# Two single-expert rounds at the end of a mixture-of-experts layer, with row arrays of their own

## The chip, the core and the metric

The kernel runs on one core of a Trainium2 chip. The metric is the device time of one execution in microseconds (us). The engines are TensorE (PE in the rows, its weight loads PEld), VectorE (DVE), ScalarE (ACT), GpSimd (POOL) and SyncE (SP), which issues most DMA transfers. All DMA queues of the core share 16 DMA engines.

## The reference

One layer of a hybrid decoder in float32, for 512 tokens of width 1024: a state-space group and a differential attention group side by side, cross-attention over 256 memory tokens, and a mixture of experts, with a final RMSNorm. Everything up to the router is the same before and after the change. What the change touches is this part:

```
scores  = sigmoid(t @ w_router)                    # 512 x 64
eidx    = top 8 of 64 experts per token (from the best 4 of 8 groups)
gw      = scores[eidx] / sum * 2.5
y[t, k] = (silu(t @ w_gate[e]) * (t @ w_up[e])) @ w_down[e] * gw[t, k]     # e = eidx[t, k]
routed  = sum over k of y[t, k]
h       = h + routed + shared(t)
out     = rmsnorm(h) * g_final
```

Each expert has 3 MB of weights (gate and up 1024x256 each, down 256x1024), so 192 MB are read for all 64. There are 4096 pairs of a token and an expert.

## The kernel before

**Rounds.** The experts are worked off in 44 rounds of 128 token slots. A round of kind F holds one expert with up to 128 tokens, H two experts with up to 64 each, and a T group is three rounds that hold four experts with up to 96 tokens. Which expert stands where is chosen at run time by the rank of its token count; the string `GROUPS` fixes the order of the kinds. The first four rounds are F and hold experts 0 to 3. In this document experts are numbered by their place in the string (0 to 63).

**A round on the engines.** POOL gathers the round's token rows from DRAM by an indirect DMA (four rounds ahead). In the slot of round r, TensorE computes gate and up of round r (`round_gate_up`, line 1063), turns the tokens of round r + 1, computes the down product of round r - 1 (`round_down`, line 1079) and turns the hidden values of round r. After the last slot the down product of round 43 is left. ACT and DVE move the result to SBUF (`down_out`), and POOL scatters the rows by another indirect DMA (`round_scatter`, line 2099) to `expert_rows` (`yr`) in DRAM, where each of the 4096 pairs has a row of 4 KB.

**Weights.** Six buffers hold the weights of one expert each: expert x stands in buffer x % 6. Buffers 0 to 3 are `ring`, buffer 4 is `dw`, buffer 5 is parts of `z` and `act_t`. SP issues the loads of experts 6 to 63 in the order of this loop, one queue for all:

```
for r in range(NR + 1):
    gate_up_free = [x for x in range(NBUF, NE) if LAST_ROUND[x - NBUF] == r]
    down_free = [x for x in range(NBUF, NE) if LAST_ROUND[x - NBUF] == r - 1]
    if gate_up_free: sp.wait_ge(e_gu, r + 1)
    for x in gate_up_free: load_gate_up(sp, expert_at(x), x % NBUF)
    if down_free: sp.wait_ge(e_y, r)
    for x in down_free: load_down(sp, expert_at(x), x % NBUF)
```

Experts 0 to 3 are loaded earlier; those of 4 and 5 stand at the head of this queue (gate and up of both, then down of both).

**Skipped passes.** Behind the rounds stand four passes for inputs with an expert of more than 128 tokens, or too many large experts. Each engine reads a count from SBUF and branches over each pass (`needs_pass`, line 490). With this input all four are skipped on all five engines.

**The end.** POOL waits for all scatters, passes its four branches and raises `s_rows`. SP then loads `expert_rows` in eight pieces of 2 MB (half a token tile: 128 tokens, 4 of their 8 rows), through six buffers in `ring`, and behind the second piece the final gain vector `gf`, spread to 128 partitions. VectorE first waits for `gf` (`s_rt`), then for each piece adds the left 512 columns of its four rows to `h` (three additions, `sum_half`, line 1458), while TensorE adds up the right 512 columns in a PSUM bank by products with the identity (line 1152). After each second piece VectorE adds the bank to `h`, ACT computes the sum of squares (line 1440) and the root, and `finish` scales the tile (line 2013), which SP stores.

Of the kernel before, what the change touches and what calls it, by code (L numbers as in the profile page):

```python
# [24 lines left out]
F32 = mybir.dt.float32  # L25
# [3 lines left out]
P = 128  # L29
D = 1024  # L30
S = 512
NT = S // P
# [29 lines left out]
C_ID, C_ONE, C_CAUSAL, C_FREQ, C_SLOT, C_BEFORE, C_FOLD, C_KEY = 0, 128, 192, 320, 352, 356, 420, 484  # L62
NCONST = 485
QW, NQ = 32, 4
FIXED, FULL, THREE = 4, 8, 24
NBUF = 6

GROUPS = "FFFF" + "HFTHHFTHHFTHFHFTHHFTHHFTHHFH"  # L70
UNITS, RANK_AT = [], []


# [41 lines left out]
def shape_constants():  # L115

    c = np.zeros((P, NCONST), np.float32)
    c[:, C_ID:C_ID + P] = np.eye(P)
    c[:, C_ONE:C_ONE + NE] = 1.0
    q, k = np.arange(P)[:, None], np.arange(P)[None, :]  # L120
    c[:, C_CAUSAL:C_CAUSAL + P] = np.where(k <= q, 0.0, -BIG)
    c[:, C_FREQ:C_FREQ + DQ // 2] = 10000.0 ** (-np.arange(0, DQ, 2) / DQ)
    for i in range(NT):
        c[:, C_SLOT + i] = S * TOPK + 1 - TOPK * (P * i + np.arange(P))
    a, b = np.arange(NG)[:, None], np.arange(NG)[None, :]
    c[:, C_BEFORE:C_BEFORE + NG * NG] = (b < a).astype(np.float32).ravel()
# [10 lines left out]
    return np.concatenate([c, late], axis=1)  # L137
# [11 lines left out]
def hybrid_layer(nc, t, consts, out):  # L149
# [5 lines left out]
    def sem(name):  # L155
        return ctx.enter_context(nc.semaphore(name))
# [35 lines left out]
    K = 256  # L192
# [51 lines left out]
    TGW = D + NE  # L244
    tg = nc.dram_tensor("tokens_gates", (S, TGW), F32, kind="Internal").ap()
    yr = nc.dram_tensor("expert_rows", (S * TOPK, D), F32, kind="Internal").ap()
    tvd = nc.dram_tensor("slot_values", (NE, S), F32, kind="Internal").ap()


# [163 lines left out]
    e_yea = sem("e_down_evac_act")  # L413
    e_yev = sem("e_down_evac_dve")
    s_rows = sem("all_rows_scattered")
    s_yl = [sem(f"rows_loaded{i}") for i in range(6)]
    s_red = sem("half_rows_summed")
    s_prs = sem("half_rows_summed_pe")
# [53 lines left out]
    yo = [view(z, (8 + b * 4) * K, D) for b in range(2)]  # L472

    gf = z[:, 0:D]
    half_rows = [view(ringf, b * 4 * D, 4, D) for b in range(6)]
    sq_junk = view(act_t, 0, NT, D)

    def ring_wgu(j):
# [15 lines left out]
    def scattered(e, j):  # L494

        if isinstance(e, int):
            return 16 * (e // 2)
        return (e - j) * 8 + 16 * (j // 2)

    def gathered(e, j):  # L500

# [12 lines left out]
    def load_expert(sp, e, j):  # L514
        load_gate_up(sp, e, j)
        load_down(sp, e, j)


    @block.sync
    def _(sp):  # L520
# [109 lines left out]
        for p in range(PASSES):  # L630
            with needs_pass(sp, p):
                if p == 0:
                    sp.wait_ge(e_y, NR)
                    sp.wait_ge(e_gu, NR)
                    sp.dma_start(tv[0:NE, :], tvd).then_inc(s_tg, 16)
                with sp.Fori(0, NE // 4) as it:
                    for j in range(4):
                        sp.wait_ge(e_y, it * 4 + (NR + NE * p - 3 + j))
                        load_expert(sp, it * 4 + j, j)

        sp.wait_ge(s_rows, 1)
# [15 lines left out]
    def _(pe):  # L657
# [488 lines left out]
                pe.wait_ge(s_tab, p + 2)  # L1146
                one_pass(p)

        for n in range(2 * NT):
            pe.wait_ge(s_yl[n % 6], 16 * (n // 6 + 1))  # L1150
            for k in range(TOPK // 2):
                ins = pe.matmul(ps[:, n // 2, :], ident, half_rows[n % 6][:, k, 512:D],  # L1152
                                start=(n % 2 == 0 and k == 0), stop=(n % 2 == 1 and k == TOPK // 2 - 1))
            ins.then_inc(s_prs, 1)


# [1 line left out]
    def _(act):  # L1158
# [277 lines left out]
                one_pass(p)  # L1436

        for i in range(NT):
            act.wait_ge(s_red, 2 * i + 2)
# [5 lines left out]
    def _(dve):  # L1445
# [450 lines left out]
        def addresses(p):  # L1896

            dve.wait_ge(s_srf, p + 1)
            if p == 0:
                dve.tensor_copy(ecol, ps[:, 0, NE:NE + NR])  # L1900
                dve.tensor_copy(eid[:], ps[0:1, 0, 2 * NE:3 * NE])
            else:
                dve.wait_ge(s_idx, 2 * (NR + NE * (p - 1)))
# [88 lines left out]


        steps[0], chain[0] = 0, s_dvt
        def sum_half(n):

            i, buf = n // 2, half_rows[n % 6]
            dve.wait_ge(s_yl[n % 6], 16 * (n // 6 + 1))
            link(add(buf[:, 0:2, 0:512], buf[:, 0:2, 0:512], buf[:, 2:4, 0:512]))
            link(add(buf[:, 0, 0:512], buf[:, 0, 0:512], buf[:, 1, 0:512]))  # L2000
            if n % 2:
                dve.wait_ge(s_red, n)
            ins = add(h[:, i, 0:512], h[:, i, 0:512], buf[:, 0, 0:512])
            if n % 2:
                dve.wait_ge(s_prs, n + 1)
                ins = add(h[:, i, 512:D], h[:, i, 512:D], ps[:, i, :])
            ins.then_inc(s_red, 1)

        def finish(i):

# [6 lines left out]
        for n in range(2 * NT):  # L2017
# [7 lines left out]
    def _(pool):  # L2025
# [40 lines left out]
        def expert(e, j, col, tail=False):  # L2066

            if not tail:
                pool.wait_ge(e_xtr, e + 1)
                pool.wait_ge(e_gc, e + 1)  # L2070
                gather(j, col + 4, e * 2 + 5)
            pool.wait_ge(e_yea, e + 1)
            pool.wait_ge(e_yev, e + 1)

            index_of(4 + j % 2, 1, col, e * 2 + (5 - j if tail else 6))
# [26 lines left out]
        def all_scattered(n):  # L2102

            for b in range(2):
                pool.wait_ge(y_out[b], 8 * n)

        def one_pass(p):
            base = NR + NE * p
            pool.wait_ge(e_xtr, base)
            pool.wait_ge(e_gc, base)  # L2110
            for b in range(4):
                gather(b, b, 2 * base + 1 + b)
# [31 lines left out]
        pool.wait_ge(s_cnti, 1)  # L2144
        for p in range(PASSES):
            with needs_pass(pool, p):
                pool.wait_ge(s_tab, p + 2)
                one_pass(p)
        pool.sem_inc(s_rows, 1)

    ctx.close()

# [17 lines left out]
```

## Time and profile before

| | |
|---|---|
| median of 3 runs | 1252.87 us (1252.67 to 1253.21) |
| the profiled execution | 1253.46 us, its span 1251.7 us |
| busy in the span | PE 1103.7 us (88%), DVE 396.3 (32%), ACT 220.9 (18%), POOL 147.0 (12%) |
| last product of the rounds ends | 1180.15 us |
| first load of expert rows issued | 1196.14 us |
| mean granted clock of TensorE | 0.948 |

Times in the rows are microseconds from the start of the span. Matmuls are pipelined, so the busy time of PE is not its peak. The profile names for each idle time the event that ended it; "issue" is a wait for which it shows none.

### The profile page before, as it was taken

The numbers are of one execution on the slowest core, as the hardware profiler recorded it, in microseconds if no ns is written. First come the engines' busy times: TensorE is split into PE (matmuls) and PEld (weight loads), VectorE is DVE, ScalarE is ACT, GpSimd is POOL, SyncE is SP. The second block draws the span as 40 slices with busy tenths as digits, with TensorE's granted clock in tenths as the row PEclk, the third lists the DMA queues.
The fourth block names the chain that finished last, engine by engine and source line by source line (L and its number), as shares of the span: only waits on it lengthen the run. The fifth ranks groups of instructions, "written<-read, shape, count | busy, mean of one in ns | idle before, by whom it ended". The sixth has DMA issues, their size and how long they took to land. (4 is left out here: it accounts for less than half of the span.)

```text
span 1251.7 us, 13295 instructions
## 1 busy us (share of the span) xinstructions
PE 1103.7 (88%) x5027; PEld 529.4 (42%) x5027; DVE 396.3 (32%) x927; ACT 220.9 (18%) x481; POOL 147.0 (12%) x194
## 2 busy tenths in 40 slices
PE   5999798887899969997999999997999889989635
PEld 3444586654444454443454343332433333423212
DVE  1684565353211030049421221211212111211127
ACT  3121422344102031031011111111111111111101
POOL 3000005020000000000212212121121112111100
PEclk8999898988899998999999999998999889989979
DMA  6225322310135410332499999999999999999277
GB/s 198 68 69 133 64 102 43 135 68 2 66 133 202 168 34 0 101 133 109 167 405 396 408 418 421 421 421 402 421 419 411 404 407 372 421 376 384 84 306 317
DMA packets 75820, 300.69 MB, mean 240 GB/s; under 512 B 20725, under 2 KB 24090, under 8 KB 50138
## 3 DMA queue, kind: packets, MB, share of 16 engines
q1 hardware_dynamic: 63066, 265.01, 54.6%
q0 software_dynamic: 12672, 34.62, 7.1%
q8 instruction: 47, 0.77, 0.3%
q14 instruction: 35, 0.29, 0.1%
HBM read 282.03 MB, written 27.53 MB: 247 GB/s over the span
## 5 line engine op out<-in xcount | busy, mean ns | idle before, releaser
L1063 PE MATMUL ps<-ring,z 128*32 128x512 f32 (+2 forms) x1056 | 271.2, 597 | 2.2 <-DVE z L1949 1.2
L681 PE MATMUL ps<-dw,act_t 128*128 128x512 f32 x576 | 253.1, 601 | 4.6 <-issue 3.7
L681 PEld LDWEIGHTS ps<-dw,act_t 128*128 128x128 f32 x576 | 110.6, 193 | 143.7 <-issue 142.6
L1079 PE MATMUL ps<-ring,act_t 128*64 128x512 f32 (+2 forms) x528 | 145.7, 642 | 17.0 <-issue 14.0
L1063 PEld LDWEIGHTS ps<-ring,z 128*32 128x32 f32 (+2 forms) x1056 | 88.3, 134 | 115.0 <-issue 112.9
L1063 PE MATMUL ps<-z 128*32 128x512 f32 (+1 forms) x272 | 80.4, 605 | 6.3 <-issue 6.3
L1063 PE MATMUL ps<-dw,z 128*32 128x512 f32 (+2 forms) x272 | 77.7, 594 | 0.0
L1924 DVE COPY z<-ps 128x512 f32<-128x512 f32 x44 | 30.4, 691 | 138.8 <-PE ps L1079 138.8
L1079 PEld LDWEIGHTS ps<-ring,act_t 128*64 128x64 f32 (+2 forms) x528 | 43.9, 140 | 71.3 <-issue 67.4
L1403 ACT ACTIVATE tok<-ps 128x256 f32<-128x256 f32 x44 | 16.9, 383 | 308.9 <-PE ps L1063 308.9
L2055 POOL COPY ixb<-tabs 128x1 uint32<-128x1 uint32 x88 | 16.6, 188 | 412.4 <-DVE z L1924 394.2
L1959 DVE SCALAR_TENSOR_TENSOR act_t<-tok,gcb,ps 128x256 f32<-128x256 f32 x22 | 10.6, 480 | 158.1 <-ACT tok L1403 158.1
L1152 PE MATMUL ps<-ring,cst 128*128 128x512 f32 x64 | 30.8, 629 | 32.9 <-DMA ring<-expert_rows 32.9
L1959 DVE SCALAR_TENSOR_TENSOR tok<-tok,gcb,ps 128x256 f32<-128x256 f32 x22 | 10.6, 481 | 149.9 <-ACT tok L1403 149.9
L681 PE MATMUL ps<-act_t,dw 128*128 128x512 f32 x128 | 55.2, 593 | 0.9 <-ACT act_t L1187 0.9
L1399 ACT ACTIVATE z<-ps 128x512 f32<-128x512 f32 x44 | 26.3, 597 | 162.4 <-PE ps L1079 162.4
L1458 DVE TENSOR_TENSOR h<-h,ps 128x512 f32<-128x512 f32 x28 | 19.0, 686 | 104.9 <-PE ps L681 101.0
L2099 POOL DMA_INDIRECT expert_rows<-z,ixb x44 | 44.7, 1015 | 36.4 <-POOL ixb L2055 36.4
L1079 PE MATMUL ps<-act_t 128*32 128x512 f32 (+1 forms) x136 | 42.6, 659 | 5.7 <-issue 5.7
L1045 PEld LDWEIGHTS ps<-cst,tok 128*128 128x128 f32 x264 | 32.7, 193 | 23.7 <-issue 23.7
L1079 PE MATMUL ps<-dw,act_t 128*32 128x512 f32 (+2 forms) x136 | 40.1, 597 | 0.8 <-DMA dw<-in_w_down 0.8
L1063 PEld LDWEIGHTS ps<-z 128*32 128x32 f32 (+1 forms) x272 | 23.1, 123 | 41.3 <-issue 40.6
(304 smaller groups left out, 1222.3 us busy)
## 6 DMA issues: line engine op xcount, KB each, us to landing
ring<-in_w_gate SPq DMA_DIRECT2D x44, 1024.0 KB, 15.3
ring<-in_w_up SPq DMA_DIRECT2D x44, 1024.0 KB, 29.3
ring<-in_w_down SPq DMA_DIRECT2D x44, 1024.0 KB, 27.8
ring<-expert_rows SPq DMA_DIRECT2D x8, 2048.0 KB, 22.0
dw<-in_w_gate SPq DMA_DIRECT2D x10, 1024.0 KB
dw<-in_w_up SPq DMA_DIRECT2D x10, 1024.0 KB
z<-in_w_gate SPq DMA_DIRECT2D x10, 1024.0 KB, 15.5
z<-in_w_up SPq DMA_DIRECT2D x10, 1024.0 KB, 28.3
```

The source lines that it names most:

```text
L681: ins = pe.matmul(ps[0:m, bank0 + j, 0:n], lhs(w, q * 4 + c4, c4, j), rhs(w, q * 4 + c4, c4, j), start=(q == 0 and c4 == 0), stop=(q == le ...
L1045: ins = pe.transpose(ps[:, c // 4, (c % 4) * P:(c % 4 + 1) * P], xg[r % 4][:, c:D:NC_D], ident)
L1063: ins = pe.matmul(ps[rows, 2 + r % 2, :], xtt[r % 2][:, c, rows], ring_wgu(x % NBUF)[:, :, c, :], start=(c == 0), stop=(c == NC_D - 1))
L1079: ins = pe.matmul(ps[rows, 5 + n, :], htt[r % 2][:, c, rows], ring_wd(x % NBUF)[:, c, n * 512:(n + 1) * 512], start=(c == 0), stop=(c == 1))
L1152: ins = pe.matmul(ps[:, n // 2, :], ident, half_rows[n % 6][:, k, 512:D], start=(n % 2 == 0 and k == 0), stop=(n % 2 == 1 and k == TOPK // ...
L1399: act.activation(yo[j % 2][:, 0:512], ps[:, 5, :], ACT.Copy).then_inc(e_yea, 1)
L1403: act.activation(slu[r % 2], ps[:, 2 + r % 2, 0:DE], ACT.Silu).then_inc(e_si, 1)
L1458: return dve.tensor_tensor(o, a, b, ALU.add)
L1924: dve.tensor_copy(yo[j % 2][:, 512:D], ps[:, 6, :]).then_inc(e_yev, 1)
L1959: dve.scalar_tensor_tensor(out=hid[r % 2], in0=slu[r % 2], scalar=gcb[:, r % 4:r % 4 + 1], in1=ps[:, 2 + r % 2, DE:2 * DE], op0=ALU.mult, ...
L2055: pool.tensor_copy(ixb[:, b:b + 1], tabs[:, which, col:col + 1] if isinstance(col, int) else tabs[:, which, bass.ds(col, 1)]).then_inc(s_p ...
L2099: pool.indirect_dma_start(yr, bass.IndirectOffsetOnAxis(ap=ixb[:, b:b + 1], axis=0), yo[r % 2], None, bounds_check=last_row, oob_is_err=Fa ...
```

## The change

The order of the kinds becomes `HTHFHTHFHHTHFFHTHFHTHFHHTHFF` behind the first four F, so the last two rounds (42 and 43) are F. Their results are scattered by token into two new arrays of 512x1024 (`late_rows`), which POOL fills with zeros early in the kernel; their rows in `expert_rows` are filled with zeros too, between the gathers of rounds 2 and 3. SP no longer waits for `s_rows` outside of the passes: it waits for the scatters of 42 rounds, then loads six row pieces into buffers that are free while rounds 42 and 43 run (three in `ring`, one in `dw`, one in `z`, one more in `ring`), then `gf`, then the two late arrays into buffers of pieces that have been summed, then the last two row pieces. The sums go over ten pieces, the three first tiles are completed after the eighth.

```diff
-GROUPS = "FFFF" + "HFTHHFTHHFTHFHFTHHFTHHFTHHFH"
+GROUPS = "FFFF" + "HTHFHTHFHHTHFFHTHFHTHFHHTHFF"
...
-    half_rows = [view(ringf, b * 4 * D, 4, D) for b in range(6)]
+    half_rows = [view(ringf, 0, 4, D), view(ringf, 4 * D, 4, D), view(ringf, 8 * D, 4, D), view(dwf, 0, 4, D),
+                 view(z, 16 * K, 4, D), view(ringf, 12 * D, 4, D), view(ringf, 16 * D, 4, D), view(ringf, 20 * D, 4, D)]
+    PIECES = [("rows", n, n) for n in range(6)] + [("late", b, b) for b in range(LATE)] + [("rows", 6, 6), ("rows", 7, 7)]
+    buffer_free = {0: (42, 42), 5: (43, 42), 6: (44, 43), 8: (44, 44)}
...
-        sp.wait_ge(s_rows, 1)
+                sp.wait_ge(s_rows, p + 1)
...
-        for n in range(2 * NT):
-            if n >= 6:
-                sp.wait_ge(s_red, n - 5)
-                sp.wait_ge(s_prs, n - 5)
-            sp.dma_start(half_rows[n % 6], yrv[n // 2, n % 2]).then_inc(s_yl[n % 6], 16)
-            if n == 1:
+        for b in range(2):
+            sp.wait_ge(y_out[b], 8 * NR - 16)
+        for n, (kind, src, buf) in enumerate(PIECES):
+            if n in buffer_free:
+                sp.wait_ge(e_gu, buffer_free[n][0])
+                sp.wait_ge(e_y, buffer_free[n][1])
+            if kind == "rows":
+                sp.dma_start(half_rows[buf], yrv[src // 2, src % 2]).then_inc(s_yl[n % 6], 16)
+            else:
+                if src == 0:
+                    sp.wait_ge(s_late, SCATTERED)
+                sp.wait_ge(s_red, buf + 1)
+                sp.wait_ge(s_prs, buf + 1)
+                sp.dma_start(half_rows[buf], late_rows[src].rearrange("(i p) d -> p i d", p=P)).then_inc(s_yl[n % 6], 16)
+            if n == 5:
                 sp.dma_start(gf, t["g_final"].rearrange("(o d) -> o d", o=1).to_broadcast([P, D])).then_inc(s_rt, 16)
...
+        for n, (kind, src, buf) in enumerate(PIECES):
             pe.wait_ge(s_yl[n % 6], 16 * (n // 6 + 1))
             for k in range(TOPK // 2):
+                i = src // 2 if kind == "rows" else k
+                if kind == "rows":
+                    start, stop = src % 2 == 0 and k == 0 and i < NT - 1, src == 2 * NT - 1 and k == TOPK // 2 - 1
+                else:
+                    start, stop = src == 0 and i == NT - 1, src == LATE - 1 and i < NT - 1
+                ins = pe.matmul(ps[:, i, :], ident, half_rows[buf][:, k, 512:D], start=start, stop=stop)
...
+        def sum_piece(n, kind, src, buf):
+            rows = half_rows[buf]
             dve.wait_ge(s_yl[n % 6], 16 * (n // 6 + 1))
+            if kind == "late":
+                dve.wait_ge(s_red, summed[0])
+                in_turn(add(h[:, :, 0:512], h[:, :, 0:512], rows[:, :, 0:512]))
+                return
+            i = src // 2
+            link(add(rows[:, 0:2, 0:512], rows[:, 0:2, 0:512], rows[:, 2:4, 0:512]))
+            link(add(rows[:, 0, 0:512], rows[:, 0, 0:512], rows[:, 1, 0:512]))
+            if summed[0]:
+                dve.wait_ge(s_red, summed[0])
+            in_turn(add(h[:, i, 0:512], h[:, i, 0:512], rows[:, 0, 0:512]))
...
         dve.wait_ge(s_rt, 16 * 5)
-        for n in range(2 * NT):
-            sum_half(n)
-            if n and n % 2 == 0:
-                finish(n // 2 - 1)
+        for n, piece in enumerate(PIECES):
+            sum_piece(n, *piece)
+            if n == 7:
+                for i in range(NT - 1):
+                    add_banks(i, n + 1)
+            if n >= 7:
+                finish(n - 7)
+        add_banks(NT - 1, len(PIECES))
         finish(NT - 1)
...
+        def zero_late_rows():
+            for b in range(LATE):
+                pool.dma_start(late_rows[b].rearrange("(i p) d -> p i d", p=P),
+                               consts[:, NCONST + NLATE:NCONST + NLATE + D].unsqueeze(1).to_broadcast([P, NT, D])
+                               ).then_inc(s_late, 16)
+        zero_late_rows()
...
-        for r in range(2, 4):
-            round_gather(r)
+        round_gather(2)
+        for r in range(NR - LATE, NR):
+            zero_late_slots(r)
+        pool.wait_ge(s_late, WRITTEN_EARLY)
+        round_gather(3)
         for r in range(NR):
             if r + 4 < NR:
                 pool.wait_ge(e_xtr, r + 1)
                 pool.wait_ge(e_gc, r + 1)
                 round_gather(r + 4)
-            round_scatter(r)
-        all_scattered(NR)
+            if r < NR - LATE:
+                round_scatter(r)
+            else:
+                late_scatter(r)
```

`add_banks(i, n)` waits until TensorE has summed n pieces and adds bank i to the right half of `h`. `zero_late_slots` is a scatter of zeros to `expert_rows`; `late_scatter` is `round_scatter` with the token number as the row and `late_rows` as the target. ACT's wait ahead of each square counts the new order. The passes, when they run, zero the late arrays again; with this input they don't run.

## Rows read from the trace of the kernel before

**Rows 1.** The page: GB/s in 40 slices of 31.3 us; the software queue's packets, MB, share.

```profile
GB/s 198 68 69 133 64 102 43 135 68 2 66 133 202 168 34 0 101 133 109 167 405 396 408 418 421 421 421 402 421 419 411 404 407 372 421 376 384 84 306 317
...
q0 software_dynamic: 12672, 34.62, 7.1%
```

**Rows 2.** Stretches: length, busy PE, PEld, DVE, ACT, POOL; granted clock, DMA share, GB/s.

```profile
266.00:274.00 8.00, 8.00 (x26) 5.28 (x25) 2.70 (x5) 0.57 (x2) 0.00 (x0) 0.63 0.00 0
...
854.00:1110.00 256.00, 235.69 (x1298) 91.80 (x1302) 49.48 (x114) 29.97 (x57) 46.25 (x76) 0.96 1.00 408
...
1170.00:1196.10 26.10, 9.11 (x34) 3.38 (x30) 2.20 (x4) 1.58 (x3) 2.32 (x4) 0.75 0.10 30
...
1196.10:1240.20 44.10, 27.14 (x56) 10.73 (x56) 25.87 (x45) 5.34 (x10) 0.00 (x0) 0.87 0.98 405
```

**Rows 3.** Timeline of PE, the expert stage: products that began after a wait for weights.

```profile
835.43 3.70 PE L1079 MATMUL ps<-ring,act_t 128*128 128x512 f32 x8 [1.91 <-DMA ring<-in_w_down]
...
918.36 3.65 PE L1079 MATMUL ps<-ring,act_t 128*64 128x512 f32 x16 [2.29 <-issue]
...
976.62 1.09 PE L1063 MATMUL ps<-z 128*64 128x512 f32 x1 [6.08 <-issue]
...
1028.28 6.02 PE L1079 MATMUL ps<-ring,act_t 128*32 128x512 f32 x32 [5.22 <-issue]
...
1109.79 1.07 PE L1079 MATMUL ps<-act_t 128*32 128x512 f32 x3 [5.67 <-issue]
```

**Rows 4.** Timeline of PE: round 43's gate and up product, and its down product.

```profile
1164.51 7.09 PE L1063 MATMUL ps<-ring,z 128*64 128x512 f32 x32
...
1176.50 3.65 PE L1079 MATMUL ps<-ring,act_t 128*64 128x512 f32 x16 [1.05 <-DVE act_t L1966]
```

**Rows 5.** Line 490, the skipped branches: ns min/median/max, first and last start.

```profile
L490 SPq TENSOR_LOAD <-ti x4: 271/272/277, 1153.5 to 1156.1; - x4
...
L490 PEldq TENSOR_LOAD <-ti x4: 300/312/488, 1176.6 to 1191.6; - x4
...
L490 PEldq COMPARE_BRANCH  x4: 3876/4298/4394, 1177.4 to 1192.2; - x4
...
L490 DVEq TENSOR_LOAD <-ti x4: 304/306/546, 1180.2 to 1187.6; - x4
```

**Rows 6.** Timeline of POOL: the scatters of rounds 41 and 43.

```profile
1166.00 0.98 POOL L2099 DMA_INDIRECT expert_rows<-z,ixb  x1 [0.80 <-POOL ixb L2055]
...
1182.00 0.98 POOL L2099 DMA_INDIRECT expert_rows<-z,ixb  x1 [0.80 <-POOL ixb L2055]
```

**Rows 7.** Line 2099, all 44 scatters: us from issue to landing.

```profile
DMA to landing us min/median/max: 4.3/8.6/9.9
```

**Rows 8.** Timeline of the end, all engines.

```profile
1196.14 0.82 SPq L647 DMA_DIRECT2D ring<-expert_rows  x2
...
1204.12 8.64 PE L1152 MATMUL ps<-ring,cst 128*128 128x512 f32 x16 [23.97 <-DMA ring<-expert_rows]
...
1210.68 1.95 DVE L1458 TENSOR_TENSOR ring<-ring 128x1024 f32<-128x1024 f32 x2 [29.80 <-DMA z<-in_g_final]
...
1213.27 1.94 DVE L1458 TENSOR_TENSOR ring<-ring 128x1024 f32<-128x1024 f32 x2
...
1217.74 1.28 ACT L1178 ACT_TABLE_LOAD   x1
...
1240.23 3.70 PE L1152 MATMUL ps<-ring,cst 128*128 128x512 f32 x8 [1.19 <-DMA ring<-expert_rows]
...
1243.97 0.69 DVE L1458 TENSOR_TENSOR h<-h,ps 128x512 f32<-128x512 f32 x1 [0.74 <-PE ps L1152]
...
1245.87 0.15 DVE L1465 TENSOR_SCALAR st<-st 128x1 f32<-128x1 f32 x1 [1.22 <-ACT act_t L1440]
...
1247.32 1.29 DVE L2013 SCALAR_TENSOR_TENSOR h<-h,st,z 128x1024 f32<-128x1024 f32 x1
```

More of the change, by code:

```diff
@@ L64 @@
 QW, NQ = 32, 4
+LATE = 2
 FIXED, FULL, THREE = 4, 8, 24
 NBUF = 6
-GROUPS = "FFFF" + "HFTHHFTHHFTHFHFTHHFTHHFTHHFH"
+GROUPS = "FFFF" + "HTHFHTHFHHTHFFHTHFHTHFHHTHFF"
 UNITS, RANK_AT = [], []
@@ L136, in shape_constants @@
     late[0:NE, L_EXP:L_EXP + QW] = e[:, None]
-    return np.concatenate([c, late], axis=1)
+    return np.concatenate([c, late, np.zeros((P, D), np.float32)], axis=1)
 INPUTS = ["x", "mem", "positions", "g_mix", "w_in", "a_re", "a_im", "log_dt", "b_re", "b_im", "c_re", "c_im",
@@ L246, in hybrid_layer @@
     yr = nc.dram_tensor("expert_rows", (S * TOPK, D), F32, kind="Internal").ap()
+    late_rows = [nc.dram_tensor(f"late_rows{b}", (S, D), F32, kind="Internal").ap() for b in range(LATE)]
     tvd = nc.dram_tensor("slot_values", (NE, S), F32, kind="Internal").ap()
@@ L415, in hybrid_layer @@
     s_rows = sem("all_rows_scattered")
+    s_late = sem("late_rows_written")
     s_yl = [sem(f"rows_loaded{i}") for i in range(6)]
@@ L496, in scattered @@
         if isinstance(e, int):
-            return 16 * (e // 2)
-        return (e - j) * 8 + 16 * (j // 2)
+            return 16 * (e // 2) - (16 if e >= NR else 0)
+        return (e - j) * 8 + 16 * (j // 2) - 16
     def gathered(e, j):
@@ L516, in load_expert @@
         load_down(sp, e, j)
+    WRITTEN_EARLY = 32 * LATE
+    SCATTERED = WRITTEN_EARLY + 16 * LATE
     @block.sync
@@ L1147, in _ @@
                 one_pass(p)
-        for n in range(2 * NT):
+        for n, (kind, src, buf) in enumerate(PIECES):
             pe.wait_ge(s_yl[n % 6], 16 * (n // 6 + 1))
             for k in range(TOPK // 2):
-                ins = pe.matmul(ps[:, n // 2, :], ident, half_rows[n % 6][:, k, 512:D],
-                                start=(n % 2 == 0 and k == 0), stop=(n % 2 == 1 and k == TOPK // 2 - 1))
+                i = src // 2 if kind == "rows" else k
[4 more added lines that the diff above has]
+                ins = pe.matmul(ps[:, i, :], ident, half_rows[buf][:, k, 512:D], start=start, stop=stop)
             ins.then_inc(s_prs, 1)
@@ L1438, in _ @@
         for i in range(NT):
-            act.wait_ge(s_red, 2 * i + 2)
+            act.wait_ge(s_red, len(PIECES) - 2 + i + 1 if i < NT - 1 else len(PIECES) + NT)
             act.activation(sq_junk[:, i, :], h[:, i, :], ACT.Square, accum_out=st[:, i:i + 1]).then_inc(s_sq, 1)
@@ L1902, in addresses @@
             else:
-                dve.wait_ge(s_idx, 2 * (NR + NE * (p - 1)))
+                dve.wait_ge(s_idx, LATE + 2 * (NR + NE * (p - 1)))
             n = NE if p else NR
@@ L1994, in _, with in_turn, add_banks @@
         steps[0], chain[0] = 0, s_dvt
-        def sum_half(n):
-            i, buf = n // 2, half_rows[n % 6]
-            dve.wait_ge(s_yl[n % 6], 16 * (n // 6 + 1))
[L1999 to L2007, printed above, removed]
+        summed = [0]
+        def in_turn(ins):
+            summed[0] += 1
+            ins.then_inc(s_red, 1)
+        def sum_piece(n, kind, src, buf):
+            rows = half_rows[buf]
+            dve.wait_ge(s_yl[n % 6], 16 * (n // 6 + 1))
+            if kind == "late":
[8 more added lines that the diff above has]
+            in_turn(add(h[:, i, 0:512], h[:, i, 0:512], rows[:, 0, 0:512]))
+        def add_banks(i, n):
+            dve.wait_ge(s_prs, n)
+            in_turn(add(h[:, i, 512:D], h[:, i, 512:D], ps[:, i, :]))
         def finish(i):
@@ L2016, in _ @@
         dve.wait_ge(s_rt, 16 * 5)
-        for n in range(2 * NT):
-            sum_half(n)
-            if n and n % 2 == 0:
-                finish(n // 2 - 1)
+        for n, piece in enumerate(PIECES):
[6 more added lines that the diff above has]
+        add_banks(NT - 1, len(PIECES))
         finish(NT - 1)
@@ L2070, in expert @@
                 pool.wait_ge(e_gc, e + 1)
-                gather(j, col + 4, e * 2 + 5)
+                gather(j, col + 4, e * 2 + (LATE + 5))
             pool.wait_ge(e_yea, e + 1)
             pool.wait_ge(e_yev, e + 1)
-            index_of(4 + j % 2, 1, col, e * 2 + (5 - j if tail else 6))
+            index_of(4 + j % 2, 1, col, e * 2 + LATE + (5 - j if tail else 6))
             pool.indirect_dma_start(yr, bass.IndirectOffsetOnAxis(ap=ixb[:, 4 + j % 2:5 + j % 2], axis=0), yo[j % 2],
@@ L2104, in all_scattered, with zero_late_slots, late_scatter @@
             for b in range(2):
-                pool.wait_ge(y_out[b], 8 * n)
+                pool.wait_ge(y_out[b], 8 * n - 16)
+            pool.wait_ge(s_late, SCATTERED)
+        def zero_late_slots(r):
+            used[0] += 1
+            b = 4 + r % 2
+            round_index(b, 1, r, used[0])
+            pool.indirect_dma_start(yr, bass.IndirectOffsetOnAxis(ap=ixb[:, b:b + 1], axis=0), xg[3][:, 0:D],
+                                    None, bounds_check=last_row, oob_is_err=False).then_inc(s_late, 16)
+        def late_scatter(r):
+            pool.wait_ge(e_yea, r + 1)
+            pool.wait_ge(e_yev, r + 1)
+            used[0] += 1
+            b = 4 + r % 2
+            round_index(b, 0, r, used[0])
+            pool.indirect_dma_start(late_rows[r - NR + LATE], bass.IndirectOffsetOnAxis(ap=ixb[:, b:b + 1], axis=0),
+                                    yo[r % 2], None, bounds_check=last_token, oob_is_err=False).then_inc(s_late, 16)
         def one_pass(p):
@@ L2111, in one_pass @@
             for b in range(4):
-                gather(b, b, 2 * base + 1 + b)
+                gather(b, b, 2 * base + LATE + 1 + b)
             for j in range(4):
@@ L2146, in _ @@
             with needs_pass(pool, p):
+                if p == 0:
+                    all_scattered(NR)
+                    zero_late_rows()
+                    pool.wait_ge(s_late, SCATTERED + 16 * LATE)
                 pool.wait_ge(s_tab, p + 2)
                 one_pass(p)
-        pool.sem_inc(s_rows, 1)
+                pool.sem_inc(s_rows, 1)
     ctx.close()
@@ L2164 @@
     arrays["in_consts"] = shape_constants()
-    consts = nc.dram_tensor("in_consts", (P, NCONST + NLATE), F32, kind="ExternalInput").ap()
+    consts = nc.dram_tensor("in_consts", (P, NCONST + NLATE + D), F32, kind="ExternalInput").ap()
     out = nc.dram_tensor("out_0", (1, S, D), F32, kind="ExternalOutput").ap()
```

## The prediction

> **What bounds the kernel now.** I read the slices of the page first, then stretches, then TensorE's waits in the expert stage, then the end in order of time. The slices show a DMA system at 400 to 420 GB/s from about 610 us on, one slice at 84 GB/s, and a last burst [rows 1]. That hole is what the change is aimed at: from 1170 to 1196 us the DMA engines are 10% busy, and then 16 MB of expert rows are read in 44 us [rows 2]. In the expert stage two limits lie close together. TensorE needs 12.0 us a round (round 43's gate and up product starts at 1164.51, the last down product ends at 1176.50 + 3.65 = 1180.15, which is 15.64 later, one round and the last down) [rows 4], but it also stops for weights; five of these stops, up to 6.1 us long, are shown [rows 3], and the granted clock of that stretch is 0.96 where 1.00 is 2.4 GHz [rows 2].
>
> Those stops give the rate at which weights arrive. I wrote out SP's load order from the group string and counted megabytes (gate and up of an expert 2, down 1; the first four experts not counted). The awaited load ends at megabyte 69 (down of expert 24), 96 (down of 33), 115 (gate and up of 42), 132 (down of 45) and 159 (down of 54); the waits end at 835.43, 918.36, 976.62, 1028.28 and 1109.79 us [rows 3]. That is 3.07, 3.07, 3.04 and 3.02 us a megabyte: the loads, not TensorE, set the pace up to 1109.79, at 408 GB/s in all [rows 2]. After that TensorE sets it to the end of round 43, which I call E (1180.15).
>
> After E: the last scatter is issued at 1182.00 [rows 6], POOL passes its four skipped branches, SP issues the first rows at 1196.14, and the end is 71.55 us after E (1251.7).
>
> **The change, part by part.**
>
> *The order of rounds.* Nothing is added to TensorE, but megabytes move. In the new string the 159th megabyte ends gate and up of expert 57, which round 38 opens with; before, it was a down that was used while round 38 ended. So after the same megabyte there are now six rounds and the last down left, where there were five and two downs: E' = 1109.8 + 5 x 12.0 + 15.64 = 1185.4 at least, if the loads run as before. A later load presses harder: down of expert 58 is megabyte 171, wanted 8.1 us into round 40. At 3.04 us a megabyte it lands 12 x 3.04 = 36.5 us later, at 1146.3. But no gathers are issued for rounds that don't exist, and gathers are about half of the 34.62 MB of the software queue [rows 1], some 0.39 MB of 4.93 MB a round, which brings a megabyte to 2.80 us and the landing to 1143.4. From there 43.5 us remain (3.9 of round 40, rounds 41 and 42, 15.64): E' is 1186.9 to 1189.8. I take 1187.5, **+7.3 us**. Bounds: 0, if the other order wastes less earlier; +9.7, by the steady rate.
>
> *Zeroing.* 4 MB of zeros are written on POOL's queue after the GELU, about where DMA is idle (share 0.00 from 266 to 274) [rows 2]; cost 0, at most 4 x 2.5 = 10 us if the next weight blocks had been wanted at once, which nothing there shows. The zeroing of the last two rounds' slots adds two scatters, about 0.7 MB, to a queue that is already full: 0 to 2.1 us, I take 0.5. It also puts round 3's gather, and the gathers behind it on POOL, some 4 us of issuing and one scatter's landing (4.3 to 9.9 us [rows 7]) later; more than two rounds of TensorE work (24 us) cover that. Without this cover it would cost the excess, one or two us.
>
> *The early rows.* Round 41's scatter was issued at 1166.00, E - 14.15 [rows 6], and lands at the earliest 4.3 us later [rows 7]. SP's own branches take 3.3 us and are long over [rows 5]. So SP issues rows 0 to 5 at about E' - 9.7, 25.7 us earlier against the end of the rounds than before (1196.14 is E + 16.0). This is the gain, and here is what stands in its way.
>
> First, VectorE waits for the final gain vector before its first sum, and this load now stands behind six pieces instead of two. Before, it landed 1210.68 - 1196.14 = 14.5 us after the first issue, with 4 MB ahead [rows 8]. A megabyte of rows takes 2.49 us (first piece there at 1204.12, eighth at 1240.23: 14.5 MB in 36.1 us) [rows 8]. Eight more MB and 0.8 MB of late scatters add 21.9: the vector lands at G = E' - 9.7 + 36.4 = **E' + 26.7**.
>
> Second, TensorE's sequencer needs four skipped branches of 4.3 us (plus 0.6 to read the count), from 1176.6 to about 1196.5, E + 16.3 [rows 5]. This was hidden behind the wait for rows and is no longer: its first piece starts at E' + 16.3.
>
> *The sums at the end.* VectorE spends 1213.27 - 1210.68 = 2.59 us on a piece [rows 8]: six take it to G + 15.5. The two late arrays are one addition of 128x2048 each; no row has that shape. A 512 takes 0.69 and a 1024 with a 512 takes 1.95, so a 1024 takes 1.26 [rows 8]; the bounds are 1.26 and four of 512 (2.76), and I take 2.3, the 1024 and twice the step of 0.57 from 512 to 1024: G + 20.1 = E' + 46.8. TensorE, from E' + 16.3, needs 8.64 for the first two pieces out of a pause, and 3.43 for each further one when it need not wait: six pieces to E' + 38.7. SP may load the first late array only when piece 0 is summed (G + 2.6 = E' + 29.3), it lands 8.0 us later (1196.14 to 1204.12), the second 5.0 after it, at E' + 42.3, and TensorE has eight pieces at E' + 46.0. So both engines meet at E' + 46 to 47, and removing either wait alone would gain nothing. Rows 6 and 7, queued on SP behind the late arrays, land at E' + 47.3 and E' + 52.2, before they are used.
>
> Then VectorE has a serial tail: three bank additions (2.1), the first tile's finish behind a square (1.2) and a table load (1.28), ready at E' + 52.5; a sum 2.6, a finish 2.74 (1245.87 to 1248.61), again both, and the last bank addition 0.7: E' + 63.9. From that addition's end to the end of the span it was 7.0 us (1244.66 to 1251.7) and stays so: E' + 70.9, against E + 71.55. The tail, for all its earlier loads, gains **0.65 us**.
>
> Sum: 7.3 + 0.5 - 0.65 = +7.1 on the profiled span of 1251.7, so about 1258.8; that execution took 1253.46 in all, 0.6 above the median 1252.87. On the median: **1260.0 us**.
>
> *A rule beside it.* The rows show TensorE standing 4.3 us at each skipped branch [rows 5]. The Trainium skill, "Runtime: NRT & Kernel Launch", section "Instruction fetch mechanics", says that a taken branch out of the small fetched window forces a DMA fetch of the target before the engine goes on; the trace agrees by its 4.3 us, and the page has no price under load. The skill's "DMA: Bandwidth & Descriptors", section "Queues, rings and completion order", says that a DMA engine takes turns between its queues packet by packet, by which such a fetch would wait little behind the rows and rival one would cost next to nothing.
>
> **The rivals.**
>
> *One: the branches get slower (0.20).* Before, they ran while DMA was 10% busy [rows 2]; now 12 MB of rows are in flight. A scatter lands in 4.3 us at the least and 8.6 in the median of the loaded stage [rows 7]. If a branch doubled likewise, TensorE would start 17 us later and have eight pieces at E' + 63: about 1276; half of that gives 1268. Against it: the branch is not a scatter.
>
> *Two: the order is neutral (0.16).* If earlier stops shrink by as much as the end loses, E' = E, and the tail's 0.65 leaves 1252 to 1253.
>
> *Three, the other side: the loads run fuller (0.12).* The stage moves 408 GB/s, while the rows at the end come at 2.49 us a megabyte, 421 GB/s. If the new order kept the queue always full, at 2.95 instead of 3.04 us a megabyte, megabyte 171 would come 15 us earlier, E' would be about 1173 and the time 1245. It decides from 3.00 us a megabyte on, where E' falls to 1180.6. For it: the queue does dip below 400 GB/s after some stops [rows 1]. Against it: four intervals agree within 0.05 us.
>
> **How the numbers follow.** The forecast (a later E, a tail that gains nothing) has 0.52, and by its bounds gives 1255.5 to 1265. Below 0.2% (2.5 us) I call it the same, which is about what a measurement can tell. Slower: 0.52 + 0.20 = 0.72; same 0.16; faster 0.12. The range reaches down through rival two and up to half of rival one: 1252 to 1270.
>
> **What would show it.** Last down product near 1187 and stops in rounds 38 to 41; first rows issued about 10 us before it; VectorE's first sum only when the gain vector lands, some 27 us after it; TensorE's first piece 16 us after it, with branches of 4.3 us; VectorE without a pause from its bank additions on, and 71 us from the last down to the end. Wrong it would be by an E' at or before 1180, or by sums that begin within 10 us of E'.

## The result, and the profile after

The changed kernel takes 1269.34 us (median of 4 runs, 1265.83 to 1269.98); the kernel before took 1252.77 us on the same chip (median of 4, 1252.42 to 1253.21). The ratio is 1.0139, with a 95% interval of 1.0111 to 1.0166: slower by 16.6 us where 7.1 was forecast. The profiled execution took 1269.25 us, its span is 1267.5 us.

The page of the kernel after: GB/s in 40 slices (31.7 us each), and the software queue.

```profile
GB/s 195 67 73 126 64 100 42 133 155 78 34 186 146 185 15 27 104 100 108 258 396 406 413 422 421 421 417 412 417 404 405 407 416 404 409 415 214 349 266 167
...
q0 software_dynamic: 14016, 39.53, 8.1%
```

Against [rows 1] the deep hole near the end (84 GB/s) is gone, and what stands in its place is a broad dip: 214, 349, 266, 167. The software queue moved 4.91 MB more, 4.2 MB of which are the zeros of the late arrays; the other 0.7 MB are the zeroed slots.

Stretches of the kernel after, columns as in [rows 2].

```profile
266.00:274.00 8.00, 5.04 (x16) 2.95 (x17) 4.88 (x6) 0.53 (x2) 4.20 (x3) 0.79 0.47 159
854.00:1110.00 256.00, 232.18 (x1256) 92.25 (x1256) 49.49 (x114) 29.97 (x57) 47.44 (x78) 0.96 1.00 409
...
1188.00:1214.00 26.00, 0.00 (x0) 0.00 (x0) 0.69 (x1) 0.60 (x1) 1.16 (x2) 0.55 0.94 376
1214.00:1244.00 30.00, 29.85 (x66) 13.20 (x67) 20.05 (x21) 0.00 (x0) 0.00 (x0) 0.94 0.71 287
```

The early rows did what they were to do: from 1188 to 1214 us, behind the last product, the DMA engines are 94% busy, where before they were 10% busy from 1170 to 1196 [rows 2]. But TensorE computes nothing in these 26 us, and VectorE 0.69 us.

The timeline of the end of the kernel after, answering to [rows 8] and [rows 4]; its first line is the last stop for weights, answering to [rows 3].

```profile
1109.75 9.88 PE L1081 MATMUL ps<-ring,z 128*32 128x512 f32 x64 [4.73 <-issue]
...
1174.26 0.98 POOL L2146 DMA_INDIRECT expert_rows<-z,ixb  x1 [0.80 <-POOL ixb L2102]
1176.98 1.30 SPq L659 DMA_DIRECT2D ring<-expert_rows  x3
...
1184.31 3.67 PE L1097 MATMUL ps<-ring,act_t 128*128 128x512 f32 x8 [0.93 <-DVE act_t L1988]
...
1214.15 12.38 PE L1175 MATMUL ps<-ring,cst 128*128 128x512 f32 x24 [26.17 <-issue]
...
1218.82 1.95 DVE L1480 TENSOR_TENSOR ring<-ring 128x1024 f32<-128x1024 f32 x2 [30.11 <-DMA z<-in_g_final]
...
1221.65 2.82 SPq L665 DMA_DIRECT2D ring<-late_rows  x2
...
1243.74 1.88 DVE L1480 TENSOR_TENSOR h<-h,ps 128x512 f32<-128x512 f32 x3 [4.52 <-PE ps L1175]
```

The last down product of the rounds ends at E' = 1184.31 + 3.67 = 1187.98. SP issues the first rows 11.0 us before that. TensorE starts on its first piece 26.2 us behind E', and "issue" beside it says that the profile shows no semaphore that released it: the fifth of the six early pieces, issued at 1179.00, had landed 31.2 us later, at 1210.2, so TensorE was not waiting for its first one. VectorE starts 30.8 us behind E', released by the gain vector. Up to 1243.74 VectorE stands again, 4.52 us, and now for TensorE's banks; from there the end is 23.8 us away. From 1214 to 1244 us TensorE is busy for 29.85 of 30 us, so the late arrays did not hold it.

The skipped branches of the kernel after (ns min/median/max, first and last start), answering to [rows 5].

```profile
L496 PEldq COMPARE_BRANCH  x4: 6475/6626/6874, 1185.2 to 1207.6; - x4
...
L496 DVEq TENSOR_LOAD <-ti x4: 304/332/548, 1188.0 to 1200.3; - x4
```

TensorE's four branches take 6.6 us each instead of 4.3. VectorE's records give the same by their spacing: four counts are read from 1188.0 to 1200.3, 4.1 us apart, where it was 2.5 (1180.2 to 1187.6) [rows 5].

The chain that ended last in the kernel after (start, length, what) ties this together.

```profile
1184.31 3.67 PE ps L1097 x8
1187.98 26.17 issue
1214.15 29.57 PE ps L1175 x64
1243.71 0.02 issue
1243.74 0.70 DVE h L1480
```

I split each span in three: up to round 0 (the start of its silu on ACT), the expert stage from there to E, and the tail from E to the end of the span. Before: 620.64 + 559.51 + 71.55 = 1251.7. After: 621.09 + 566.89 + 79.52 = 1267.5. So the stage lost 7.4 us and the tail 8.0. For the tail a gain of 0.65 was forecast, so it holds 8.6 us of the miss, which is 8.7 on the spans (15.8 against 7.1).

The first part differs by up to ten us between profiles: it ends at 611.7 to 621.1 in the five kernels with late arrays and at 616.8 to 622.1 in the seven without, so writing the 4 MB of zeros shows no cost there. The stage repeats better: within 0.6 us among the five profiles with all of the change, within 0.8 among the three with the old order. So the experiments below are compared by stage and tail of their profiles beside the ratio of their medians.

### The profile page after: what moved, and what is told of

Same layout as the page of the kernel before. It is cut to its first block, busy times and chain, and to the rows that moved or that the text cites. A ratio compares the mean times of both kernels' runs of the same rounds, so it can differ in the third digit from the quotient of the medians.

```text
span 1267.5 us, 13347 instructions
## 1 busy us (share of the span) xinstructions
PE 1112.5 (88%) x5043; PEld 535.4 (42%) x5043; DVE 402.9 (32%) x929; ACT 220.7 (17%) x481; POOL 150.9 (12%) x200
## 4 chain that ended last, share of the span: by engine, by line
PE 74%; DVE 7%; DMA 6%; issue 5%; SPq 4%; ACT 3%; POOL 0%; DVEq 0%; POOLq 0%
PE ps L699 24%; PE ps L1081 20%; PE ps L1097 10%; PE ps L1063 3%; DMA dw<-in_w_down 3%; SPq L514 3%; PE ps L823 2%; PE ps L1175 2%; PE ps L836 2%; PE ps L975 1%; PE ps L1043 1%; PE ps L951 1%; PE ps L1105 1%; SPq L518 1%; DMA expert_rows<-tok,ixb 1%
## 5 line engine op out<-in xcount | busy, mean ns | idle before, releaser
L1081 PE MATMUL ps<-ring,z 128*32 128x512 f32 (+2 forms) x1120 | 252.0, 629 | 23.0 <-issue 21.8
L1097 PE MATMUL ps<-ring,act_t 128*32 128x512 f32 (+2 forms) x560 | 123.5, 596 | 3.2 <-DMA dw<-in_w_down 2.2
L1081 PE MATMUL ps<-dw,z 128*64 128x512 f32 (+1 forms) x224 | 101.0, 604 | 7.1 <-issue 7.1
L1081 PE MATMUL ps<-z 128*64 128x512 f32 (+1 forms) x256 | 86.9, 603 | 0.0
L1425 ACT ACTIVATE tok<-ps 128x256 f32<-128x256 f32 x44 | 16.9, 383 | 342.2 <-PE ps L1081 342.2
L1097 PEld LDWEIGHTS ps<-ring,act_t 128*32 128x32 f32 (+2 forms) x560 | 39.4, 132 | 62.1 <-issue 57.3
L1480 DVE TENSOR_TENSOR h<-h,ps 128x512 f32<-128x512 f32 x28 | 18.8, 685 | 107.9 <-PE ps L699 101.0
L1175 PE MATMUL ps<-ring,cst 128*128 128x512 f32 x64 | 29.7, 625 | 26.2 <-issue 26.2
L1097 PE MATMUL ps<-dw,act_t 128*64 128x512 f32 (+1 forms) x112 | 50.9, 597 | 0.5 <-issue 0.5
L1081 PEld LDWEIGHTS ps<-dw,z 128*64 128x64 f32 (+1 forms) x224 | 28.3, 131 | 40.6 <-issue 40.0
L1097 PE MATMUL ps<-act_t 128*64 128x512 f32 (+1 forms) x128 | 43.7, 597 | 0.0
## 6 DMA issues: line engine op xcount, KB each, us to landing
ring<-in_w_up SPq DMA_DIRECT2D x44, 1024.0 KB, 30.8
```

Of the source, the lines that this page charges most:

```text
L1081: ins = pe.matmul(ps[rows, 2 + r % 2, :], xtt[r % 2][:, c, rows], ring_wgu(x % NBUF)[:, :, c, :], start=(c == 0), stop=(c == NC_D - 1))
L1097: ins = pe.matmul(ps[rows, 5 + n, :], htt[r % 2][:, c, rows], ring_wd(x % NBUF)[:, c, n * 512:(n + 1) * 512], start=(c == 0), stop=(c == 1))
L1175: ins = pe.matmul(ps[:, i, :], ident, half_rows[buf][:, k, 512:D], start=start, stop=stop)
```

## The experiments

The theory after the result: the tail is longer because the branches run while the rows load, and for no other reason; the stage is longer by the order and by the zeros. Rivals: the gain vector sets the tail; the late arrays do; the stage's loss is the order alone.

**The order alone.** The kernel before with the new string, nothing else.

```diff
-GROUPS = "FFFF" + "HFTHHFTHHFTHFHFTHHFTHHFTHHFH"
+GROUPS = "FFFF" + "HTHFHTHFHHTHFFHTHFHTHFHHTHFF"
```

> The kernel before with the new group string and nothing else. Theory (the order alone moves the end of round 43 from E = 1180.2 to about 1187.5, the tail stays 71.5): about 1260, +7. Rival (the order is neutral and the zeroing or the early scatters moved E): 1253. Rival (the order costs more than 7, and something in the change hid part of it): above 1264.

Measured: 1255.03 us, ratio 1.0033 (1.0005 to 1.006); stage 563.42 us, 3.9 more than before, tail 71.36, as before. TensorE's products that began after the longest waits, in this run:

```profile
991.35 9.15 PE L1063 MATMUL ps<-ring,z 128*64 128x512 f32 x28 [6.03 <-issue]
...
1071.58 1.09 PE L1063 MATMUL ps<-dw,z 128*64 128x512 f32 x1 [4.44 <-issue]
...
1104.02 9.97 PE L1063 MATMUL ps<-ring,z 128*32 128x512 f32 x64 [4.85 <-issue]
```

The last stop is the one ahead of round 38 (1104.02), for megabyte 159, as the forecast's first step has it. The second step, a stop in round 40 for megabyte 171, does not occur. Counted from round 0's silu the last stop ends at 485.1 us (1104.02 - 618.92), 4.0 earlier than the stop for the same megabyte before (1109.79 - 620.64 = 489.15) [rows 3]; from there to E (1182.34) are 78.3 us, 2.7 more than 5 x 12.0 + 15.64. Slow products behind the stop account for these 2.7 us. The stretch behind it, columns as in [rows 2], and a product of the same form in the kernel before, without a stop ahead of it:

```profile
1104.00:1109.00 5.00, 4.98 (x24) 1.34 (x28) 0.00 (x0) 0.00 (x0) 0.00 (x0) 0.50 1.00 408
```

```profile
1116.37 7.07 PE L1063 MATMUL ps<-ring,z 128*32 128x512 f32 x64
```

After 4.85 us in which TensorE computed nothing its granted clock is 0.50, the lower of its two levels (1.2 GHz), and the 64 products of round 38 take 9.97 us instead of 7.07: 2.9 us more.

**The order and the zeroed slots.** As above, with the two scatters of zeros between the gathers of rounds 2 and 3, and a wait for both.

```diff
+        round_gather(2)
+        for r in range(NR - 2, NR):
+            ...
+            pool.indirect_dma_start(yr, ..., xg[3][:, 0:D], ...).then_inc(y_out[r % 2], 16)
+        for b in range(2):
+            pool.wait_ge(y_out[b], 16)
+        round_gather(3)
```

> The kernel before with the new group string and the two scatters of zeros between the gathers of rounds 2 and 3, which waits for them as in the change; no late arrays, old tail. Theory (the zeroing costs the rounds some 3.5 us, the difference that is left between the expert stage of the change, 566.9 us from round 0's silu to the last down product, and that of the order alone, 563.4): stage about 566.9, time 3.5 above the order alone, some 1258 to 1259. Rival (it costs 0.5 as I forecast, and the difference is spread between executions): stage about 564, time 1255.

Measured: 1259.31 us, ratio 1.0074 (1.0046 to 1.0102); stage 565.46 us, 2.0 more than the order alone.

**The order and a late gather.** As the order alone, but POOL holds the gather of round 3 back until round 1 has its gate and up product; no zeros.

```diff
+        pool.wait_ge(e_gu, 2)
         round_gather(3)
```

> The kernel before with the new group string, and POOL holds back the gather of round 3 until round 1's gate and up product is done, about as long as the zeroing does; no zeros are written. Theory (what the zeroing costs is the late gather, which lets round 3 start late): stage as with the zeros, about 566 to 567. Rival (it costs by its 0.7 MB in a full queue): stage as with the order alone, 563.4.

Measured: 1256.14 us, ratio 1.0039 (1.0021 to 1.0057); stage 563.23 us, the same as the order alone. The gather was issued 9.9 us behind round 0's silu; in the changed kernel it was 12.4, and there round 3's turning of its tokens waited for it:

```profile
642.72 1.16 PE L1063 MATMUL ps<-cst,tok 128*128 128x128 f32 x8 [1.40 <-DMA tok<-tokens_gates,ixb]
```

So a late gather alone costs nothing up to 9.9 us; the further 2.5 us, and the 1.40 us wait that they bring, were not tried apart from the zeros.

**Rows held until TensorE has passed its branches.** The changed kernel, with a semaphore that TensorE raises behind the four branches and for which SP waits ahead of the rows.

```diff
+        sp.wait_ge(s_ldt, 17)
...
+        pe.sem_inc(s_ldt, 1)
```

> The changed kernel in which SP holds the first row loads back until TensorE is past its branches, so that these run beside an idle DMA system. Theory (a jump is longer while the rows are being loaded): the four jumps fall from 6.6 to about 4.3 us each, and TensorE is past them at about E + 16. Rival (they are longer for another reason, such as the code's place): they stay at 6.6. The time is no test here: the rows come later, some 1275 to 1285.

Measured: 1279.58 us in one run; tail 93.34 us. The branches, the first rows and the first sums of this run:

```profile
L496 PEldq COMPARE_BRANCH  x4: 3788/4104/4255, 1180.7 to 1194.9; - x4
...
1199.39 2.21 SPq L660 DMA_DIRECT2D ring<-expert_rows  x3
...
1207.09 8.73 PE L1177 MATMUL ps<-ring,cst 128*128 128x512 f32 x16 [23.63 <-DMA ring<-expert_rows]
...
1232.78 1.95 DVE L1482 TENSOR_TENSOR ring<-ring 128x1024 f32<-128x1024 f32 x2 [48.58 <-DMA z<-in_g_final]
```

Without loads beside them the same four branches take 4.1 us each. It also prices the early rows: without them the tail is 93.3, with them 79.5. They are worth 13.8 us, and the rest of the change at the end costs 21.8 against 71.55. In it VectorE starts 18.8 us later than before the change (49.3 us behind the last down product instead of 30.5), since the gain vector stands behind six pieces.

**SP's direct wait alone.** The kernel before, but SP waits for all 44 scatters itself, and `s_rows` is raised and awaited only inside the passes. No late arrays, old order.

```diff
-        sp.wait_ge(s_rows, 1)
+        for b in range(2):
+            sp.wait_ge(y_out[b], 8 * NR)
```

> The kernel before in which only the wait for POOL's branches goes: SP itself waits for all scatters and then loads the eight pieces; old order, no late arrays. Theory (the tail of before is paced by the 16 MB, and TensorE only has to be past its branches when they arrive): the first rows are issued about 9.6 us earlier, TensorE and VectorE have slack between pieces, so about 1244, -9; branches of TensorE that meet loaded DMA engines get longer than 4.3 us. Rival (earlier rows gain nothing because TensorE's branches then set the start of the sums): 1250 to 1253.

Measured: 1244.71 us, ratio 0.995 (0.9933 to 0.9968); tail 64.89 us. Here the rows begin to load in the middle of TensorE's branches, which makes it the cleanest look at them. The answers for line 490 between 1179 and 1183, and between 1191 and 1196 us, and SP's first issue:

```profile
L490 PEldq COMPARE_BRANCH  x2: 4178/4272/4367, 1175.4 to 1180.4; - x2
...
L490 PEldq COMPARE_BRANCH  x2: 7104/7104/7105, 1185.5 to 1193.3; - x2
...
1185.03 2.25 SPq L649 DMA_DIRECT2D ring<-expert_rows  x2
```

The first two branches, ahead of the issue at 1185.03, take 4.2 and 4.4 us; the two behind it take 7.1 each. Same kernel, same engine, same skipped code.

**One branch around all four passes.** The changed kernel; on each engine the four passes stand inside one `needs_pass(..., 0)`, so that an input without further passes skips once.

```diff
-        for p in range(PASSES):
-            with needs_pass(pe, p):
-                ...
+        with needs_pass(pe, 0):
+            for p in range(PASSES):
+                with needs_pass(pe, p):
+                    ...
```

> The changed kernel with the four skipped branches put inside one, so that each engine takes one jump instead of four. Theory (TensorE's jumps set the sums of the end): TensorE's first piece about 20 us earlier against the last down product, VectorE's wait for the gain vector then sets the pace, eight pieces summed at about E + 51 instead of E + 56: about 1264, -5. Rival (VectorE's serial tail alone sets the end): 1269, no change. Rival (all of the jump time comes back): 1250.

Measured: 1258.74 us, ratio 1.006 (1.0038 to 1.0081); stage 566.87 us, tail 70.22 us, 9.3 less than the changed kernel. Its first sums:

```profile
1181.85 13.60 PE L1177 MATMUL ps<-ring,cst 128*128 128x512 f32 x24 [3.26 <-issue]
...
1204.72 1.95 DVE L1483 TENSOR_TENSOR ring<-ring 128x1024 f32<-128x1024 f32 x2 [25.41 <-DMA z<-in_g_final]
```

TensorE starts 3.3 us behind the last down product (1178.58), VectorE 26.1 us behind it, still with the gain vector, and the eight pieces are summed and the banks free to add at 46.5 us. This is the forecast's tail almost to the digit (26.7, 46.8, and 70.9 for the whole), and a larger gain than was expected of this run, which had the banks free at 51 us.

**The gain vector early.** The changed kernel, with `gf` loaded ahead of the pieces into a part of `dw` that is free; the last two row pieces also wait for earlier sums.

```diff
-    gf = z[:, 0:D]
+    gf = dwf[:, 4 * D:5 * D]
...
+        sp.wait_ge(e_y, 42)
+        sp.dma_start(gf, ...).then_inc(s_rt, 16)
...
         for n, (kind, src, buf) in enumerate(PIECES):
...
+            if n >= 8:
+                sp.wait_ge(s_red, n - 5)
+                sp.wait_ge(s_prs, n - 5)
...
-            if n == 5:
-                sp.dma_start(gf, ...).then_inc(s_rt, 16)
```

> The changed kernel with the final gain vector in a part of the down weights of buffer 4, loaded ahead of the row pieces, so that VectorE's first sum doesn't wait for it. Theory (TensorE's branches set the sums; it has eight pieces at E + 55.7 whatever VectorE does): the bank additions begin at about E + 55, time within 2 us of the changed kernel, ratio to before about 1.013. Rival (the wait for the gain vector sets the end): 5 to 15 us faster, ratio 1.002 to 1.009.

Measured: 1267.26 us, ratio 1.0132 (1.0106 to 1.0158), tail 79.44 us: nothing. VectorE's first sum starts 11 us earlier (19.6 us behind the last down product; its own branches hold it until then), but the banks are added at 55.7 us as in the changed kernel, since TensorE starts at 26.2 us.

**Both.** One branch and the early gain vector: the two diffs above, on the changed kernel.

> The changed kernel with one branch and the early gain vector together. Theory (with both waits gone the late arrays set the pace: scattered at about E + 11, loaded behind the early rows at E + 22 to E + 32, then VectorE's serial tail of 24 us): the end at about E + 60 instead of E + 70 with one branch alone, ratio about 0.998. Rival (removing the second wait gains nothing beyond the first): ratio 1.006, as with one branch alone.

Measured: 1250.07 us, ratio 0.9991 (0.9968 to 1.0013); stage 566.48 us, tail 62.49 us. With TensorE's branches out of the way the gain vector is worth a further 7.7 us of tail. TensorE now starts 4.6 us behind the last down product (1186.91), and the late arrays set the pace:

```profile
1191.49 12.92 PE L1180 MATMUL ps<-ring,cst 128*128 128x512 f32 x24 [4.57 <-issue]
...
1221.87 2.29 DVE L1486 TENSOR_TENSOR h<-h,ring 128x2048 f32<-128x2048 f32 x1 [2.81 <-DMA ring<-late_rows]
```

The tail is 9.1 us shorter than before the change, but the slower stage eats most of that, and the ratio can't be told from 1.

**The useful part by itself.** The kernel before with the direct wait and one branch: old order, no late arrays, no zeros (the diffs of the direct wait and of one branch).

> The kernel before (old order, no late arrays) with two edits: SP waits for the scatters itself, and the four passes stand inside one branch. Theory (a jump beside loading rows costs TensorE 6 to 7 us; with one of them it is ready before the first rows, so the 16 MB set the pace again): the end at about E + 62.5 instead of E + 64.9 with the direct wait alone, ratio about 0.993. Rival (the jumps were not what held the direct wait back): ratio 0.995.

Measured: 1240.38 us, ratio 0.9895 (0.9835 to 0.9955); stage 559.02 us, tail 60.18 us. TensorE's first piece starts 12.7 us behind the last down product, released by the rows; with the direct wait alone it started 22.3 us behind it, after its branches. The tail is 4.7 us shorter than with the direct wait alone, though the intervals of the two ratios overlap. The last run is this kernel with another order:

```diff
-GROUPS = "FFFF" + "HFTHHFTHHFTHFHFTHHFTHHFTHHFH"
+GROUPS = "FFFF" + "HHHHFHFHFHHFTTFFTHTFTHFTHHHH"
```

> The same with another order of the kinds behind the first four F: HHHHFHFHFHHFTTFFTHTFTHFTHHHH, which puts the rounds that need the most weights for their time at the start, where the queue still has a lead, and at the end, where the loads are nearly done. By the load ledger (about 3 us a megabyte, 12 us a round) its last rounds should end some 5 us earlier: stage about 554 to 556 instead of 559.5, ratio about 0.989. Rival (the order of the stops changes but not the end, as these ledgers over-count): stage 559, ratio 0.993.

Measured: 1235.5 us, ratio 0.9886 (0.9834 to 0.9938); stage 555.04 us, tail 60.65 us. The same stretch of both, columns as in [rows 2], first the old order, then the other:

```profile
854.00:1110.00 256.00, 235.69 (x1294) 92.05 (x1294) 49.46 (x114) 30.00 (x57) 46.31 (x76) 0.96 1.00 409
```

```profile
854.00:1110.00 256.00, 247.88 (x1558) 95.13 (x1558) 53.11 (x122) 32.15 (x61) 50.31 (x84) 0.99 1.00 405
```

At about the same DMA rate TensorE is busy 12 us longer in this stretch, at a granted clock of 0.99 instead of 0.96: its stops moved elsewhere. In this profile the stage is 4.0 us shorter, but the two intervals overlap, so whether the order adds to the direct wait is open. Both beat the kernel before and the changed one.

## Why the prediction was wrong in size

The direction and the shape of it held: a later end of the rounds, and a tail that the early loads do not shorten. The step that failed is one term of the sums at the end, mis-sized: **"TensorE's sequencer needs four skipped branches of 4.3 us"**. They took 6.6 us each, because the rows now load beside them. This was rival one, "the branches get slower", at half of the doubling that it names, for which it gave 1268.

- *The branches.* Four of them sum to 26.6 us instead of 16.9 in [rows 5]. TensorE's first piece came at E' + 26.2 instead of E' + 16.3: 9.9 us late. That the loads cause it is shown two ways: with the rows held, a branch takes 4.1 us again; and in the direct wait it goes from 4.4 to 7.1 us from one branch to the next, as the first row is issued. That TensorE's branches set the tail is shown by one branch in place of four, which takes 9.3 us off it. The argument against the rival, that a branch is not a scatter, was no measurement; the loaded price could have been bounded from the scatter's 4.3 to 8.6 [rows 7] as a cost of the likeliest case.
- *Both engines meet.* "Removing either wait alone would gain nothing" was worked out for 4.3 us branches and not tried with such. With 6.6, TensorE alone sets the end, so the gain vector alone is worth 0.1 us, one branch 9.3, and both 17.0.
- *The tail.* First rows 11.0 us ahead of E' (9.7 forecast: round 41's scatter landed in 2.7 us, where 4.3 was the least in [rows 7]), gain vector at 30.8 (26.7), eight pieces 29.6 us of work from TensorE's start (29.7), serial part 23.8 (24.1). VectorE's addition of a late array, for which no row existed, took 2.29 us (2.3). The gain vector's 4.1 us were off the path; why it landed so late no run looked into (with one branch it landed at 26.1). In sum 79.5 instead of 70.9: the 9.9 of TensorE, less the 0.8 by which VectorE was to be the later, less 0.3 and rounding.
- *The order and the zeros.* E' moved by 7.83 us (7.8 forecast), 7.38 of it in the stage, but that is luck: two errors cancel in it. The order alone is 3.9 in the stage, not 7.3: by the forecast's steps it would have been 5.3 for megabyte 159 and 2.0 more for megabyte 171. The last stop is where the ledger has it, ahead of round 38, but the load came 4.0 us earlier, what follows took 2.7 longer, and megabyte 171 stopped nothing (5.3 - 4.0 + 2.7 = 4.0, as measured but for rounding). The 2.7 are the slow products behind the stop: the forecast's step from megabyte 159 to E' takes 12.0 us for every round and nothing for the lower clock after a stop. The zeros cost about 2.0 (alone) to 3.3 us (the mean stage of the five kernels with all of the change, 566.7, against 563.4), not 0.5: the upper bound of 2.1 for 0.7 MB was nearer. What the last 1.3 us are stays open: the arrays' 4 MB are written at about 270 us, as forecast, long before the stage.
- *Round 3's gather.* "More than two rounds of TensorE work cover that" failed by 1.40 us. The gather was issued 16.8 us later (633.50 against 616.71; 16.3 counted from round 0's silu), not at most some 14: the second zero scatter needed 13.2 us to land, above the 9.9 of [rows 7].
- *Rivals two and three.* The order is not neutral: alone it is slower by its whole interval. Fuller loads were true in part, by the 4.0 us above; in the changed kernel the same stop ends 488.7 us behind round 0's silu (1109.75 - 621.09), so the zeros took most of it back.

## What to carry to other kernels

An operation hidden behind a wait has a price only for the state in which it was seen: when the wait goes and the DMA fills up, price it again under load, as a cost of the likeliest case. Nest rare passes inside one branch, so that the common input skips once, and let the engine that needs a result wait for it directly instead of behind another engine's skipped code: these two gave about 1.0% here (the interval is 0.45 to 1.65%) without a byte of zeros. Where two engines meet at the same point, remove both waits in one experiment before either is called worthless.

## What the runs showed of the hardware

**A skipped branch gets longer while DMA is loaded.** On TensorE 3.8 to 4.4 us in quiet stretches, and beside the rows 6.5 to 6.9 (changed kernel), 7.1 (direct wait) or 5.9 to 7.3 (early gain vector). The single branch goes the same way: 3.4 and 4.0 us in the last two kernels, where no rows are under way yet, 6.0 and 7.3 in the two with early rows. The instruction queues on the page of the profile suggest that such branches move data: the changed kernel, then the one with one branch per engine.

```profile
q8 instruction: 47, 0.77, 0.2%
q14 instruction: 35, 0.29, 0.1%
```

```profile
q8 instruction: 41, 0.67, 0.2%
q14 instruction: 30, 0.25, 0.1%
```

Fifteen branches fewer (three on each of five engines) are 11 packets and 0.14 MB fewer. The Trainium skill, "Runtime: NRT & Kernel Launch", section "Instruction fetch mechanics", has a taken branch out of the fetched window wait for a DMA fetch; these rows agree. By the Trainium skill's page "DMA: Bandwidth & Descriptors", section "Queues, rings and completion order", a DMA engine takes turns between its queues by packets, which had made a near-free fetch plausible; the branches' 3.8 to 4.4 and 5.9 to 7.3 us disagree with that reading. Which part of the fetch waits (its own packet, or what it reads from) no run here shows.

**Two scatters of zeros took 10.9 and 13.2 us to land** beside the first weight loads: issued at 617.21 and 619.26 us, they hold POOL up to 632.49, ahead of the gather at 633.50. Timeline of POOL in the kernel after:

```profile
617.21 1.02 POOL L2160 DMA_INDIRECT expert_rows<-tok,ixb  x1 [0.84 <-POOL ixb L2102]
619.26 0.99 POOL L2160 DMA_INDIRECT expert_rows<-tok,ixb  x1 [0.83 <-POOL ixb L2102]
...
632.49 0.18 POOL L2102 COPY ixb<-tabs 128x1 uint32<-128x1 uint32 x1 [12.24 <-DMA expert_rows<-tok,ixb]
633.50 1.04 POOL L2136 DMA_INDIRECT tok<-tokens_gates,ixb  x1 [0.83 <-POOL ixb L2102]
```

All 44 scatters before landed in 4.3 to 9.9 us [rows 7]; in the kernel after the 42 to the same array took 2.7 to 12.0.
